# A decoder layer on eight cores: w_up cast in two periods, w_in written back once all of it is in, x loaded ahead of the casts

### What is the reference?

```python
u = rmsnorm(h, norm_mix_w)                       # h = x
proj = u @ w_in                                  # 1024 -> 2816
hq, hf, hi, hg, att = split(proj)                # HGRN2 heads and attention heads
f = lb + (1 - lb) * sigmoid(hf)
o_hg = rmsnorm(hgrn2_chunkwise(hq * SC, 1 - f, hi, log(f)), hg_norm_w) * silu(hg)
o_att = sliding_window_attention_with_sinks(att + b_attn, sinks)   # window 128
h = h + concat(o_hg, o_att) @ w_out              # 1024 -> 1024
v = rmsnorm(h, norm_ffn_w)
gate = causal_depthwise_conv(v @ w_gate, conv_w, conv_b)           # 1024 -> 2816, 3 taps
h = h + (silu(gate) * (v @ w_up)) @ w_down       # 2816 -> 1024
return rmsnorm(h, final_norm_w)
```

### What does the change do?

- The stream now notes for each use whether it is cast and whether it is written back. Tiles of `w_up` are cast at their first and second use and written back at the second; all other tiles as before.
- The write-backs of the 11 tiles of `w_in` wait until the last of them has landed. SyncE issues the write-back of tile j-3 after the load of tile j.
- At the start GpSimd issues the first casts later: none before the first tile of x is handled, then up to 1, 2, 4 (before: 1 at once, then up to 2, 3, 5, 7).
- In the second period GpSimd has new steps at which it issues the casts of `w_up`.
- The small constants are computed by ScalarE and VectorE at the step "masks", after the first norm, and no longer ahead of it. The norm weights' second part is loaded right after x.

```diff
+LAG = 3
...
+        use = uses[mat, ti] = uses.get((mat, ti), 0) + 1
+        if use == 1:
             copy_at[mat, ti] = copies
             copies += a * b
-        stream.append((src[:, o:o + a * b], a, b, copy_at[mat, ti], first))
+        back = 2 if mat == "up" else 1
+        stream.append((src[:, o:o + a * b], a, b, copy_at[mat, ti], use <= back, use == back))
...
             if kind == "n1q" and t == 0:
-                return (2, 3, 5, 7)[step[2]]
+                return (0, 1, 2, 4)[step[2]]
...
+            if kind == "dn" and t == 0 and step[2] == 1 and step[3] == 1 and step[5] == 1:
+                return w_down_at(t, 1, step[4]) + NW + 1
-            if kind == "op" and t == 0:
-                return w_out_at(t, 0) + NW
+            if kind == "op" and (t == 0 or (t == 1 and step[2] == 3)):
+                return w_out_at(t, 0) + (NW if t == 0 else NW + N_OUT)
...
         @block.gpsimd
...
-            cast(1)
             e.memset(nhalf, -0.5)
...
         @block.sync
...
+            def write_back(j):
+
+                _, a, b, at, _, back = stream[j]
+                if back:
+                    if j < len(IN_W):
+                        e.wait_ge(*landing(len(IN_W) - 1))
+                    e.wait_ge(*landing(j))
+                    e.dma_start(out=scr_d[:, at:at + a * b], in_=wsl[j % NW][:, 0:a * b]).then_inc(d_wb[j % NW], 16)
+
+            e.dma_start(out=nw3[:, 1:3, :], in_=nw_d[:, 1:3, :]).then_inc(d_nw2, 16)
+            for j, (_, a, b, at, cast_it, _) in enumerate(stream):
                 slot = j % NW
-                if j == 4:
-                    e.dma_start(out=nw3[:, 1:3, :], in_=nw_d[:, 1:3, :]).then_inc(d_nw2, 16)
-                tile, copy = wsl[slot][:, 0:a * b], scr_d[:, at:at + a * b]
-                if first:
-                    e.wait_ge(*landing(j))
-                    e.dma_start(out=copy, in_=tile).then_inc(d_wb[slot], 16)
-                else:
+                if not cast_it:
                     e.wait_ge(*done_with[j - NW])
-                    if stream[j - NW][4]:
+                    if stream[j - NW][5]:
                         e.wait_ge(d_wb[slot], 16 * wb_with[j - NW])
                     by = copied_by[at]
                     e.wait_ge(d_wb[by % NW], 16 * wb_with[by])
-                    e.dma_start(out=tile, in_=copy).then_inc(d_w[slot], 16)
+                    e.dma_start(out=wsl[slot][:, 0:a * b], in_=scr_d[:, at:at + a * b]).then_inc(d_w[slot], 16)
+                if j >= LAG:
+                    write_back(j - LAG)
```

More of the change, by code:

```diff
@@ L360, in build_nc @@
     stream = []
-    copy_at, copies = {}, 0
+    copy_at, uses, copies = {}, {}, 0
     def stream_add(mat, src, tiles, ti):
@@ L365, in stream_add @@
         o, a, b = tiles[ti]
-        first = (mat, ti) not in copy_at
-        if first:
+        use = uses[mat, ti] = uses.get((mat, ti), 0) + 1
+        if use == 1:
             copy_at[mat, ti] = copies
             copies += a * b
-        stream.append((src[:, o:o + a * b], a, b, copy_at[mat, ti], first))
+        back = 2 if mat == "up" else 1
+        stream.append((src[:, o:o + a * b], a, b, copy_at[mat, ti], use <= back, use == back))
     for t in range(NT + 1):
@@ L388, in build_nc @@
                 stream_add("up", wu_d, W_GU_TILES, g)
[L390 to L393, removed]
+    cast_with, wb_with, copied_by = [], [], {}
+    cast_count, wb_count = [0] * NW, [0] * NW
+    for j, (_, _, _, at, cast_it, back) in enumerate(stream):
+        cast_count[j % NW] += cast_it
+        wb_count[j % NW] += back
+        if back:
             copied_by[at] = j
+        cast_with.append(cast_count[j % NW])
         wb_with.append(wb_count[j % NW])
@@ L554, in wtile @@
         def wtile(j):
-            _, a, b, _, _ = stream[j]
+            _, a, b = stream[j][:3]
             return wsl[j % NW][:, 0:a * b].rearrange("p (a b) -> p a b", b=b)
@@ L560, in landing @@
             if stream[j][4]:
-                return d_wc[j % NW], 16 * wb_with[j]
-            return d_w[j % NW], 16 * (j // NW + 1 - wb_with[j])
+                return d_wc[j % NW], 16 * cast_with[j]
+            return d_w[j % NW], 16 * (j // NW + 1 - cast_with[j])
         def cols(s):
@@ L780, in square @@
                 e.activation(out=ub[:], in_=xin, func=AF.Square, accum_out=stat[:, n:n + 1]).then_inc(done, 1)
[L782 to L786, removed]
             for step in plan():
@@ L789, in _ @@
                 xb = t % 2
-                if kind == "n1q":
+                if kind == "masks":
+                    e.wait_ge(v_c0, 1)
+                    e.activation(out=tmp4, in_=tmp4, func=AF.Exp).then_inc(a_c0, 1)
+                    e.wait_ge(v_cst, 2)
+                    e.activation(out=lnoml, in_=oml, func=AF.Ln)
+                    e.activation(out=esink, in_=cst[:, C_SINK:C_SINK + 8], func=AF.Exp).then_inc(a_cst, 1)
+                elif kind == "n1q":
                     s = step[2]
@@ L902, in _ @@
         def _(e):
[L903 to L911, removed]
             for step in plan():
@@ L915, in _ @@
                 if kind == "masks":
+                    e.wait_ge(d_cst, 16)
+                    e.tensor_tensor(out=tmp4, in0=cst[:, C_LBL + 4:C_LBL + 8], in1=cst[:, C_LBL:C_LBL + 4], op=ALU.subtract).then_inc(v_c0, 1)
+                    e.wait_ge(a_c0, 1)
+                    e.tensor_scalar_add(out=lb, in0=tmp4, scalar1=1.0).then_inc(v_c0, 1)
+                    e.wait_ge(v_c0, 2)
+                    e.reciprocal(out=lb, in_=lb).then_inc(v_c0, 1)
+                    e.wait_ge(v_c0, 3)
+                    e.tensor_tensor(out=oml, in0=tmp4, in1=lb, op=ALU.mult).then_inc(v_cst, 1)
+                    e.tensor_scalar_mul(out=bq8, in0=cst[:, C_BQ:C_BQ + 4], scalar1=0.125).then_inc(v_cst, 1)
                     e.wait_ge(g_am, 1)
@@ L1036, in cast @@
                 for j in range(asked, min(until, len(stream))):
-                    src, a, b, at, first = stream[j]
+                    src, a, b, _, cast_it, _ = stream[j]
                     slot = j % NW
-                    if first:
+                    if cast_it:
                         if j >= NW:
                             e.wait_ge(*done_with[j - NW])
-                            if stream[j - NW][4]:
+                            if stream[j - NW][5]:
                                 e.wait_ge(d_wb[slot], 16 * wb_with[j - NW])
@@ L1120, in _ @@
                 e.dma_start(out=xt[0][:, s, :], in_=x_d[s * P:(s + 1) * P, :]).then_inc(d_x0[s], 16)
-            for j, (_, a, b, at, first) in enumerate(stream):
-                slot = j % NW
-                if j == 4:
-                    e.dma_start(out=nw3[:, 1:3, :], in_=nw_d[:, 1:3, :]).then_inc(d_nw2, 16)
-                tile, copy = wsl[slot][:, 0:a * b], scr_d[:, at:at + a * b]
-                if first:
-                    e.wait_ge(*landing(j))
-                    e.dma_start(out=copy, in_=tile).then_inc(d_wb[slot], 16)
-                else:
+            def write_back(j):
+                _, a, b, at, _, back = stream[j]
+                if back:
+                    if j < len(IN_W):
[4 more added lines that the diff above has]
+            for j, (_, a, b, at, cast_it, _) in enumerate(stream):
+                slot = j % NW
+                if not cast_it:
                     e.wait_ge(*done_with[j - NW])
-                    if stream[j - NW][4]:
+                    if stream[j - NW][5]:
                         e.wait_ge(d_wb[slot], 16 * wb_with[j - NW])
```

### Where does the old version spend its time?

How to read it: one execution, slowest core, us unless ns; L and a number is a source line. 1 busy time by engine, 2 the same in 40 slices (tenths; PEclk the granted TensorE clock), 3 DMA queues, 4 the chain that set the end, 5 groups by cost and what they waited for, 6 DMA issues and landing times.

```text
span 1644.6 us, 26928 instructions; the slowest of 8 cores (1633.6 to 1644.6 us)
## 1 busy us (share of the span) xinstructions
PE 1528.6 (93%) x8534; PEld 719.9 (44%) x8534; DVE 949.6 (58%) x1607; ACT 775.7 (47%) x1349; POOL 144.7 (9%) x355
## 2 busy tenths in 40 slices
PE   3957999899999999999998999989999999999996
PEld 1423444444444444444444444444444444444443
DVE  2654556557655676547666475656765566554752
ACT  3633466345643456425573356534564355642531
POOL 3001100111000100001000110001100010000100
PEclk9968999999999999999999999999999999999998
DMA  9996998567422964238533485326741285423641
GB/s 201 217 214 123 233 243 207 140 206 230 149 63 72 285 200 136 66 126 261 170 99 95 167 244 142 96 71 223 233 141 52 83 281 193 135 81 136 214 122 59
DMA packets 73289, 263.50 MB, mean 160 GB/s; under 512 B 8128, under 2 KB 8256, under 8 KB 73024
## 3 DMA queue, kind: packets, MB, share of 16 engines
q1 hardware_dynamic: 58032, 207.24, 40.3%
q0 software_dynamic: 15120, 54.53, 15.3%
HBM read 244.96 MB, written 41.94 MB: 174 GB/s over the span
## 4 chain that ended last, share of the span: by engine, by line
PE 78%; DVE 7%; issue 5%; DMA 5%; ACT 3%; POOL 0%; DVEq 0%; SPq 0%; ACTq 0%; POOLq 0%
PE ps L774 36%; PE ps L731 16%; PE ps L619 13%; PE ps L745 6%; DMA xt<-x 3%; DMA wsl<-w_in 2%; PE ps L615 2%; DVE stmp L986 2%; PE ps L583 1%; ACT PT L844 1%; PE ps L645 1%; DVE t L994 1%; DVE Sst L990 1%; DVE ubf L929 1%; PE ps L661 1%
## 5 line engine op out<-in xcount | busy, mean ns | idle before, releaser
L774 PE MATMUL ps<-shared,wsl 128*128 128x512 bf16 x2816 | 618.1, 381 | 5.3 <-DVE actT L1027 3.8
L774 PEld LDWEIGHTS ps<-shared,wsl 128*128 128x128 bf16 x2816 | 275.1, 98 | 334.3 <-issue 11.3
L731 PE MATMUL ps<-wsl,actT 128*128 128x512 bf16 x1408 | 339.7, 389 | 6.2 <-DVE xt L1001 5.2
L890 ACT ACTIVATE shared<-ps,csts 128x512 f32<-128x512 f32 x176 | 136.7, 776 | 267.0 <-PE ps L774 266.8
L619 PE MATMUL ps<-uT,wsl 128*128 128x512 bf16 x1088 | 243.5, 381 | 2.3 <-ACT uT L804 1.4
L731 PEld LDWEIGHTS ps<-wsl,actT 128*128 128x128 bf16 x1408 | 133.6, 100 | 161.5 <-issue 22.7
L1017 DVE SCALAR_TENSOR_TENSOR shared<-ps,csts,shared 128x511 f32<-128x511 f32 x176 | 131.5, 747 | 107.7 <-ACT carry L893 107.0
L619 PEld LDWEIGHTS ps<-uT,wsl 128*128 128x128 bf16 x1088 | 104.8, 98 | 128.9 <-issue 9.5
L780 ACT ACTIVATE ubf<-xt 128x1024 bf16<-128x1024 f32 x96 | 100.9, 1051 | 126.7 <-DVE xt L1007 72.7
L929 DVE SCALAR_TENSOR_TENSOR ubf<-xt,stat,nw3s 128x1024 bf16<-128x1024 f32 x64 | 82.2, 1284 | 119.8 <-POOL stat L1051 116.0
L1019 DVE SCALAR_TENSOR_TENSOR shared<-ps,csts,shared 128x510 f32<-128x510 f32 x176 | 131.8, 749 | 19.0 <-DVE shared L1017 0.9
(11 more groups left out here) (112 smaller groups left out, 1597.0 us busy)
## 6 DMA issues: line engine op xcount, KB each, us to landing
wsl<-wscr SPq DMA_DIRECT2D x329, 512.0 KB, 4.9
wscr<-wsl SPq DMA_DIRECT2D x47, 512.0 KB, 11.7
xt<-x POOLq DMA_DIRECT2D x28, 512.0 KB, 8.4
out<-xt POOLq DMA_DIRECT2D x28, 512.0 KB, 7.2
wsl<-w_in POOLq DMA_DIRECT2D x11, 512.0 KB, 16.7
wsl<-w_gate POOLq DMA_DIRECT2D x11, 512.0 KB, 29.0
wsl<-w_up POOLq DMA_DIRECT2D x11, 512.0 KB, 24.1
wsl<-w_down POOLq DMA_DIRECT2D x10, 512.0 KB, 11.3
```

Source lines behind the costliest of these rows:

```text
L731: m = e.matmul(ps[bank], lhsT=actT[:, c, cols(s)], rhs=w[:, fc, :], start=(c == 0), stop=(c == NFC - 1))
L774: m = e.matmul(ps[bank], lhsT=w[:, kc, cols(c % 2)], rhs=vT[:, kc, :], start=(kc == 0), stop=(kc == KC - 1))
L890: e.activation(out=cA[c % 2], in_=src, func=AF.Identity, scale=convw[:, c, 2:3], bias=convb[:, c:c + 1])
```

### How fast was the old version?

| | |
|---|---|
| time, median of 3 runs | 1645.3 us (1645.21 to 1645.77) |
| the profiled execution's own time | 1646.18 us |
| its span (slowest core) | 1644.6 us; all cores 1633.6 to 1644.6 |
| TensorE matmul, busy | 1528.6 us (93%) |
| VectorE, ScalarE, GpSimd, busy | 949.6 (58%), 775.7 (47%), 144.7 us (9%) |
| hardware queue (SyncE's transfers) | 207.24 MB, 40.3% of the 16 engines' span |
| software queue (GpSimd's transfers: casts, x, out) | 54.53 MB, 15.3% |
| slot from `wscr`, issue to landing | 4.9 us (median) |
| x tile; casts of w_in, w_gate, w_up | 8.4; 16.7, 29.0, 24.1 us |

### Faster or slower?

About level: a run takes 0.47% less time than it did.

With the change the kernel took 1637.8 us (median of 7 executions) against 1645.4 us before (7 executions, 1645.21 to 1645.82): 7.6 us less, ratio 0.9953, 95% interval 0.994 to 0.9966. Chosen so, the changed kernel took 1636.3 to 1639.4 us, median 1637.5, in five executions; the kernel before, run again beside the experiments, had medians of 1644.3 and 1644.7 us.

The account below looks back on a forecast made before the run. The prediction took the late first matmul, waiting for x, and the first period's feed-forward stage, with full transfer engines, as what matters. Terms -10 -1 -5 +2, about -14, gave 1631 us, range 1623 to 1640.

Parts of the forecast that it names:

- The start: forecast -10: Before the first matmul: with casts and a write-back gone from in front of x, it comes at 20 us, gaining 10.
- three casts and a write-back: At the start, transfers beside the last tiles of x; taking them from in front of x was put at 11.6 us.
- the end of the path: Norm, transposes and copy between x landing and the first matmul; claimed to stay as it was.
- The hi chunks: forecast -1: Input stage, first period: w_in in by about 50 us, before hi chunks near 57; a wait of about 1.3 us goes.
- The wait of 1.27 us that the forecast meant: First period: the wait behind the 40.75 us transfer, put at about 1.3 us, was to go.
- The first feed-forward stage: forecast -5: First period: without 11 write-backs of w_up, 19 us of transfer, most of the wait for x goes: 5 us.
- The second feed-forward stage: forecast +2: Second period: 11 casts for copies and 11 write-backs add about 36 us of transfer; x lands later, charged 2 us.
- eleven slots: Second period: said to cover engines 0.84 busy in 360 to 400 us, fuller than they can bear for long.
- way to the other side: Second period: stores and x queue behind casts, TensorE stalls at each norm, loses 20 us, giving 1651; slower had chance 0.05.
- forecast of -14: Whole kernel: the sum -10 -1 -5 +2, about -14 us, giving 1631 us; faster had chance 0.91.

### Why the prediction came true, and where its terms were off

**The main cause.** The kernel gained 7.6 us (1645.4 to 1637.8) because the first period starts sooner and keeps its lead. Casts of w_in are issued behind x and no longer ahead of it: the last tile of x lands 9.9 us after its issue where it took 20.1, and the first matmul of the input stage begins at 22.3 us for 30.25. With the casts put back at their old steps and all else kept, the stage began at 30.0 to 31.1 us and the kernel took 1643.9 us, for 1644.3 of the kernel before beside it. The lead lasts only because the write-backs of w_in are held back: without that the start was as early, but the last tile of w_in was in at 66.8 us and not at 51.0, the matmuls waited for it, and the kernel took 1645.1 us. Casting w_up twice added nothing that the time shows: with w_up cast once and the rest kept it took 1636.2 and 1636.9 us. The small constants, moved behind the first norm, stayed moved in all these kernels; what that is worth by itself is not shown.

**The start: forecast -10, measured -7.9.** Right in kind. The forecast took three casts and a write-back, 11.6 us, from in front of x, let the end of the path stay as it was, and entered 10 of the 11.6 us without saying why. The last tile of x indeed landed 10.2 us sooner (13.33 for 23.51 us; the 18.8 us that the forecast gave it belong to the third tile, it took 20.1); the write-back had no part in it, for with the casts alone put back the third tile took 19.4 us to land, as long as before. The step that failed is that the end of the path stays: from the landing of the last tile to the first matmul it took 6.7 us before and 9.0 after. ScalarE squares the tiles and also copies their transposes, in program order. Before, it began to square the last tile 0.3 us after the tile had landed. Now it does so 2.8 us after (16.09 us), because it first waits for the transposes of the second tile and copies them:

```profile
15.17 1.02 ACT L814 ACTIVATE uT<-ps 128x1024 bf16<-128x1024 bf16 x1 [1.63 <-PE ps L592]
16.09 1.05 ACT L789 ACTIVATE ubf<-xt 128x1024 bf16<-128x1024 f32 x1
```

**The hi chunks: forecast -1, measured -1.0 on this pair of cores.** The wait of 1.27 us that the forecast meant is gone; all of w_in was in by 51 us, as forecast (about 50). But the input and mixer stages as a whole took 110.0 to 113.3 us on the eight cores before and 109.4 to 114.0 after, so that a gain of 1 us there is not shown.

**The first feed-forward stage: forecast -5, measured -6.9** on the slowest core of each profile, -4.7 on average. The mechanism is confirmed twice. With w_up cast once TensorE's stall of 3.86 us is back and the stage takes 83.5 to 89.0 us for 79.2 to 79.6; with w_up cast twice but written back in the first period it takes 82.7 to 87.6 us. What the forecast did not see is that before the change the long stall stood on four of the eight cores only (stage 86.4 to 86.9 us against 81.1 to 82.4); on the others the gain is 1.5 to 3 us.

**The second feed-forward stage: forecast +2, measured +9.7** (5.7 to 9.7 by core). This is the term that was mis-sized. The forecast counted 36 us more of transfer and then let eleven slots cover it. The count was good: from 325 to 425 us the engines' share went from 0.66 to 1.01, 35 us more. But the slots hold weight tiles, and what came late was x: a store of the output took 21.28 us to land, issued behind the casts, and the next x needs its buffer. GpSimd waited for it, and VectorE and TensorE for GpSimd. TensorE's busy time in those 100 us fell from 100.00 to 92.9 us. That is the forecast's way to the other side, at half the size it was given (20 us).

Putting that one wait right does not cure it. When ScalarE issued the store on a queue of its own, it landed in 12.1 us (median) and not 19.6, yet the stage grew from 83.4-87.4 to 89.0-92.7 us and TensorE waited for weight tiles. When the write-backs of w_up were taken out of the second period and the second casts kept, the engines' share fell to 0.86 and the stage to 77.8 to 82.2 us. When SyncE's write-backs came six places behind the loads and not three, with the same bytes, it took 90.1 to 93.7 us. But the share alone does not set the loss either: with the write-backs of w_in not held back one core had the same share of 1.01 and took 78.7 us, its first new x in 32 us after the stage began; in the changed kernel x was in after 37 to 41 us. So the added transfers are the cause of the loss, and its size goes with which transfer lands late, and by how much; that last step is read across cores and kernels, and no run moved x alone. The page "DMA: Bandwidth & Descriptors" of the Trainium skill says in its section "Issuing engines are not separate DMA queues" that transfers started by ScalarE, SyncE or GpSimd run on the same 16 engines and interleave. This case agrees: the store's own queue brought the store forward and the stage no gain.

**Not in the forecast: -3.5 us after the last matmul,** 12.0 us before and 8.5 after. It is the length of GpSimd's last instruction, a drain of 9.24 us before and 5.73 after (see the last section). Without it the sum of the profiles would be -6.3 us. Both kernels that cast w_up once had the longer drain; averaged over the cores, casting it twice gave -6.8 us in the first feed-forward stage, +7.5 in the second and these -3.5. So the forecast of -14 came nearer than its terms deserved, and in part by luck: +7.7 us of underrated cost and 2.1 us of overrated start stand against 1.9 us more in the first feed-forward stage and these 3.5.

What stays open: which share of the second stage's loss is bare throughput and which is order. Two other orders of the same bytes were worse, by 5 to 7 us, and one core at the same load lost only 0.9 us.

### What carries over to other kernels?

At a kernel's start, let the few transfers that gate the first work run alone, and check that the next batch still arrives in time: here late casts without held-back write-backs, and held-back write-backs without late casts, were worth nothing and both together 8 us. Before moving transfers from one stage to another, add up the engines' busy share of the stage that receives them, and look for loads that can't be fetched ahead, such as an x whose buffer a store still holds: at 0.86 the stage lost 4.5 us at most, at 1.01 the changed kernel lost 5.7 to 9.7 us, at least as much as the other stage had gained on most cores. When a wait ends a chain while the transfer engines are full, expect another wait to take its place if you remove it.

### What did the runs show of the hardware that was not expected?

- From the end of the last matmul to the end of the span the kernel before took 12.0 us on all eight cores, and so did the kernel with w_up cast once; five kernels with w_up cast twice and the stores left on GpSimd, the changed kernel among them, took 8.5 us; with four stores moved to ScalarE's queue it was 12.6 us. The last store is not what ends it: it has landed 4.7 us before the end of the span before the change (1639.86 of 1644.6) and 1.3 us before it after (1633.46 of 1634.8). What ends it is a drain that GpSimd executes behind its last norm, and all engines wait for. It took 9.24 us before and 5.73 after (duration in ns, start in us; core 3 before, core 4 after), and 9.81 us with the four stores moved, the same on all eight cores:

```profile
L397 POOLq DRAIN  x1: 9241/9241/9241, 1635.2 to 1635.2; - x1
```

```profile
L404 POOLq DRAIN  x1: 5729/5729/5729, 1628.8 to 1628.8; - x1
```

  Why the drain differs is not shown; it does not rise or fall with what the software queue carried (9.24 us with 54.53 MB, 9.81 with 58.20, 5.73 with 60.30).
- Before the change the eight cores fell into two groups, spans of 1633.6 to 1634.9 and of 1642.4 to 1644.6 us, with the same program and all near full clock (0.972 to 0.978). About five of those nine microseconds stand in the first feed-forward stage, where the engines were at 1.0, about two ahead of it and about two in the input and mixer stages behind it. In the slower group TensorE waited for VectorE once in that stage for 3.8 to 4.5 us, and its granted clock over the stage was 0.94; in the faster group no such wait was longer than 1.5 us and the clock was 0.98 (core 3, then core 7; last three numbers PEclk, DMA share, GB/s):

```profile
143.50:229.95 86.45, 82.61 (x385) 37.52 (x386) 49.80 (x88) 39.45 (x78) 11.01 (x23) 0.94 0.99 220
```

```profile
141.03:222.15 81.12, 79.92 (x385) 36.45 (x386) 49.54 (x88) 39.80 (x78) 11.01 (x23) 0.98 1.00 229
```

  After the change the cores lie within 6.4 us.
